# Reordering the first loads of a single-core transformer stack, with a table load and two waits moved

### What does this kernel compute?

```python
def rms_norm(x, g):
    xf = x.astype(jnp.float32)
    y = xf * lax.rsqrt(jnp.mean(xf * xf, axis=-1, keepdims=True) + NORM_EPS)
    return (y * g.astype(jnp.float32)).astype(x.dtype)

def swiglu(x, w_gate, w_up, w_down):
    return (jax.nn.silu(x @ w_gate) * (x @ w_up)) @ w_down

def first_block(x, norm_gains, ffn_w_gate, ffn_w_up, ffn_w_down, ...):
    for layer in range(DEPTH):                       # DEPTH = 2, D_MODEL = 1024, D_FF = 2816
        g = norm_gains[layer]
        f = swiglu(rms_norm(x, g[0]), ffn_w_gate[layer, 0], ffn_w_up[layer, 0], ffn_w_down[layer, 0])
        x = x + 0.5 * rms_norm(f, g[1])
        ...                                          # mixer, second swiglu
    return x
```

### What does the change do?

The loads at the start are issued in another order: the vectors, the first quarter of x, the two weight pieces of the first panel, the other three quarters of x, and the constants. The layer's own load loop then starts at panel 1. ScalarE performs one Sqrt on a value in SBUF as its first instruction, ahead of its wait for the vectors, and waits for it. TensorE no longer waits for the constants at its start but after its first panel; VectorE waits for them before the second layer of the list.

```diff
-        def load_pieces(sp, where, src):
+        def load_pieces(sp, where, src, start=0, count=None):
...
-            panels(sp, where, one)
+            panels(sp, where, one, start, count)
...
         def ffn_sp(sp, idx, b):
-            load_pieces(sp, group(b, "ffn", 0), lambda e, s_: dram["ffn_gu"][idx, e, :, PIECE * s_:PIECE * s_ + PIECE])
+            load_pieces(sp, group(b, "ffn", 0), lambda e, s_: dram["ffn_gu"][idx, e, :, PIECE * s_:PIECE * s_ + PIECE],
+                        int(b["norm"] == 0))
...
         def ffn_pe(pe, n, b):
             g = group(b, "ffn", 0)
             panels(pe, g, lambda p: first_tiles(pe, p, b["norm"], 2), 0, 1)
+            if b["norm"] == 0:
+                pe.wait_ge(S("const_loaded"), 16)
...
             for i in range(DT // 2):
                 sp.dma_start(X[:, 2 * i:2 * i + 2, :], dram["x"][:, 2 * i:2 * i + 2, :]).then_inc(S(f"x_loaded{i}"), 16)
+                if i == 0:
+                    load_pieces(sp, group(plan[0][3], "ffn", 0), lambda e, s_: dram["ffn_gu"][0, e, :, PIECE * s_:PIECE * s_ + PIECE], 0, 1)
             sp.dma_start(CON[:], dram["con"]).then_inc(S("const_loaded"), 16)
...
             act.wait_ge(S("eps_set"), 4)
+            nc.scalar.activation(AS[:, 0, 0:1], eps[:, 1:2], ACT.Sqrt).then_inc(S("table_ready"), 1)
+            act.wait_ge(S("table_ready"), 1)
             act.wait_ge(S("vec_loaded"), 16)
...
             dve.wait_ge(S("half_gains"), 1)
-            dve.wait_ge(S("const_loaded"), 16)
             split_lo(dve, 0, 0, 0)
             split_lo(dve, 1, 0, 1)
             for pos, (kind, idx, n, b) in enumerate(plan):
                 where = group(b, kind, len(GROUPS[kind]) - 1)
+                if pos == 1:
+                    dve.wait_ge(S("const_loaded"), 16)
                 norm_dve(dve, b["norm"], input_gain(kind, idx))
...
         @block.tensor
         def _(pe):
-            pe.wait_ge(S("const_loaded"), 16)
             for pos, (kind, idx, n, b) in enumerate(plan):
```

### What does the profiler show before the change?

How to read it: one execution, slowest core, us unless ns; L and a number is a source line. 1 busy time by engine, 2 the same in 40 slices (tenths; PEclk the granted TensorE clock), 3 DMA queues, 4 the chain that set the end, 5 groups by cost and what they waited for, 6 DMA issues and landing times.

```text
span 3695.2 us, 54759 instructions
## 1 busy us (share of the span) xinstructions
PE 3520.4 (95%) x21540; PEld 2923.2 (79%) x21540; DVE 1977.4 (54%) x2724; ACT 1474.0 (40%) x2212; POOL 20.6 (1%) x38
## 2 busy tenths in 40 slices
PE   7999995799999999999999999999999998989998
PEld 6888775678887888897778888778788896778887
DVE  4442469854434443335754424856677348557753
ACT  3332432243323332335643324655444247454432
POOL 0000000000000000000000000000000000000000
PEclk9999996699999999999999999999999999999999
DMA  3223220022232223222022233012233330222232
GB/s 121 96 95 97 77 74 9 2 80 96 96 94 83 96 96 96 82 91 75 18 80 96 95 97 93 30 40 83 90 100 94 96 97 13 69 81 91 96 98 90
DMA packets 84098, 296.08 MB, mean 80 GB/s; under 512 B 9504, under 2 KB 9504, under 8 KB 83680
## 3 DMA queue, kind: packets, MB, share of 16 engines
q1 hardware_dynamic: 82512, 288.24, 24.4%
q0 software_dynamic: 1424, 5.51, 0.5%
HBM read 291.61 MB, written 2.10 MB: 79 GB/s over the span
## 4 chain that ended last, share of the span: by engine, by line
PE 87%; DVE 7%; ACT 2%; issue 2%; DMA 1%; SPq 0%; DVEq 0%; ACTq 0%
PE PS L254 22%; PE PS L245 22%; PE PS L246 22%; PE PS L343 2%; PE PS L346 2%; PE PS L344 2%; PE PS L996 2%; PE PS L1007 1%; PE PS L1020 1%; PE PS L377 1%; DVE H_LO L470 1%; DVE WK L2556 1%; DVE WLO L221 1%; ACT WHI L217 1%; PE PS L384 1%
## 5 line engine op out<-in xcount | busy, mean ns | idle before, releaser
L245 PE MATMUL PS<-WK_R,WHI 128*128 128x512 f32 (+1 forms) x3680 | 1430.6, 389 | 16.4 <-DVE WLO L221 7.5
L246 PE MATMUL PS<-WK_R,WLO 128*128 128x512 f32 (+1 forms) x3680 | 1425.0, 388 | 0.0
L221 DVE TENSOR_TENSOR WLO<-RAW,WHI 128x1024 fp32r<-128x1024 f32 x563 | 689.0, 1224 | 1203.2 <-ACT WHI L217 1200.6
L217 ACT ACTIVATE WHI<-RAW 128x1024 fp32r<-128x1024 f32 x563 | 596.0, 1059 | 997.2 <-PE PS L254 822.3
L245 PEld LDWEIGHTS PS<-WK_R,WHI 128*128 128x128 f32 x3680 | 692.5, 188 | 168.6 <-issue 23.3
L246 PEld LDWEIGHTS PS<-WK_R,WLO 128*128 128x128 f32 x3680 | 692.5, 188 | 140.7 <-issue 0.7
L254 PE MATMUL PS<-H_LO,WHI 128*128 128x512 f32 x2680 | 673.1, 391 | 4.7 <-DVE H_LO L470 4.5
L254 PEld LDWEIGHTS PS<-H_LO,WHI 128*128 128x128 f32 x2680 | 502.0, 188 | 118.3 <-DVE H_LO L470 15.9
L254 PE MATMUL PS<-HID_LO,WHI 128*128 128x512 f32 x1056 | 263.2, 389 | 0.0
L254 PEld LDWEIGHTS PS<-HID_LO,WHI 128*128 128x128 f32 x1056 | 197.9, 188 | 40.9
L1188 DVE SCALAR_TENSOR_TENSOR SC<-SC,VEC 128x511 f32<-128x511 f32 x176 | 132.2, 751 | 110.5 <-ACT SC L1155 98.6
(11 more groups left out here) (378 smaller groups left out, 3559.0 us busy)
## 6 DMA issues: line engine op xcount, KB each, us to landing
RAW<-in_ffn_gu SPq DMA_DIRECT2D x176, 512.0 KB, 3.4
RAW<-in_f_up SPq DMA_DIRECT2D x88, 512.0 KB, 3.6
RAW<-in_ffn_dn SPq DMA_DIRECT2D x64, 512.0 KB, 3.5
RAW<-in_c_in SPq DMA_DIRECT2D x32, 512.0 KB, 3.4
RAW<-in_f_dn SPq DMA_DIRECT2D x32, 512.0 KB, 3.5
RAW<-in_ffn_dn SPq DMA_DIRECT2D x32, 384.0 KB, 3.1
RAW<-in_a_in SPq DMA_DIRECT2D x22, 512.0 KB, 3.5
RAW<-in_b_out SPq DMA_DIRECT2D x16, 512.0 KB, 3.6
```

What stands on the lines that cost most here:

```text
L217: nc.scalar.activation(WHI[:, slot, :], RAW[:, slot, :], ACT.Copy).then_inc(S("w_hi"), 1)
L221: nc.vector.tensor_tensor(WLO[:, slot, :], RAW[:, slot, :], WHI[:, slot, :].bitcast(F32), ALU.subtract).then_inc(S("w_lo"), 1)
L245: pe.matmul(o, WHI[:, slot, w], hi(k), start=(first and b_ == 0), stop=False)
L246: pe.matmul(o, WLO[:, slot, w], hi(k), start=False, stop=False)
```

### What were the times without the change?

| what | value |
|---|---|
| time, median of 3 runs | 3700.81 us (3695.28 to 3701.74) |
| time of the profiled execution | 3697.01 us |
| its span in the profile | 3695.2 us |
| mean granted TensorE clock | 0.977 |
| PE busy | 3520.4 us (95%) |
| DVE busy | 1977.4 us (54%) |
| ACT busy | 1474.0 us (40%) |
| chain that ended last, by engine | PE 87%, DVE 7%, ACT 2%, issue 2%, DMA 1% |
| VEC load, size | 363.5 KB |
| x loads, size | 4 of 512.0 KB |
| CON load, size | 768.0 KB |
| first weight pieces, size | 2 of 512.0 KB |

### What happened to the run time?

Run time stayed within half a per cent, down by 0.24%.

| what | before | after |
|---|---|---|
| time, median of 9 runs each | 3699.37 us (3695.28 to 3703.41) | 3690.38 us (3688.63 to 3696.04) |
| ratio, 95% interval | | 0.9976 [0.9966, 0.9986] |
| time of the profiled execution | 3697.01 us | 3689.66 us |
| its span | 3695.2 us | 3687.9 us |
| first matmul | 18.86 us | 11.43 us |

The kernel became faster by 9.0 us in the medians, with an interval of 5 to 13 us (0.0014 and 0.0034 of 3699.37). That is 0.24%, and the interval reaches from 0.14% to 0.34%. The two profiled executions differ by 7.3 us in span.

The account below looks back on a forecast made before the run. The prediction took one serial chain (weights land, table load, rounding, remainders) to bound TensorE's start, which moves from 18.86 to about 11.1 us, 7.8 less, passed whole to the end: 3692.8 us, range 3688.5 to 3697.5.

Parts of the forecast that it names:

- Earlier start, earlier end: Whole kernel: TensorE is busy 95% of the span, so an earlier start ends the kernel earlier by the same time; 7.8 us.
- The landing of the pieces: At the start: first x load lands at about 6.3 us, each weight piece takes 1.3, so they land at about 7.6 and 8.9.
- The allowance for an earlier landing: Weight pieces perhaps land 0.7 us earlier, since bytes of later loads were already moving when the first quarter of x had landed.
- The table load: ScalarE, between the weights' landing and the first rounding: the table load leaves the serial chain, 1.28 us less.
- The load that stood before the norm's first root: ScalarE, the later Sqrt table load: probably goes too, off the chain and worth nothing.
- The moved waits: Waits for the constants: no price given; constants land near 14.6 us, ahead of their first use after the first panel.
- The size: Whole kernel: 3692.8 us; faster by over 0.2% (7.4 us) 0.52, within 0.2% 0.44, slower by over 0.2% 0.04.
- The way it could have become slower: Mid-kernel: stretch at granted clock 0.6 lasts some 25 us longer, losing 10 us less 7.8, or 3703 us; slower 0.04.

### Why was the prediction right, and where it was off?

**The main cause.** The kernel is faster by 9.0 us (3699.37 to 3690.38, ratio 0.9976 [0.9966, 0.9986]) because TensorE starts 7.4 us earlier (first matmul at 11.43 instead of 18.86 us) and everything behind it keeps that distance in the two profiles: 7.37 us at 0.4 ms, 7.33 at the output's stores. The start is early because the two weight pieces of the first panel land earlier. ScalarE is released by the first at 7.82 instead of 13.91, 6.1 us less, and another 1.3 us comes from the table load that no longer stands between the landing and the first rounding.

**Earlier start, earlier end: right.** The prediction said that TensorE, busy 95% of the span, would pass the gain on. It did, to 0.1 us in the profiles of the two kernels. In eight profiled executions of six kernels, with first matmuls between 11.43 and 18.86, the way from there to 0.4 ms took between 383.6 and 384.5 us, so this far it is shown. From there to the stores they took 3284.5 to 3288.7 us, in no order of the start; that the two profiles agree to 0.1 us there is luck within this scatter.

**The landing of the pieces: right to 0.2 us in this profile, and too early by up to 1.0 in others.** The prediction's sum was the landing of the first quarter of x (6.3 us) and 1.3 us for each piece, so 7.6 and 8.9, perhaps 0.7 earlier. ScalarE was released at 7.82 and 9.03. The allowance for an earlier landing was wrong in sign: in three more executions with this order ahead of the pieces, the first piece released it at 8.42, 8.52 and 8.59. That the position in the queue is the cause was shown by moving the pieces alone. Behind all of x the first landed at 11.94, later by 1.1 to 1.4 us for each 512 KB load that went ahead (1.37 against this profile's 7.82), and behind the constants too at 14.29; the first matmuls followed at 15.55 and 17.89. The Trainium skill, in "DMA: Bandwidth & Descriptors", section "Queues, rings and completion order", warns that completion is not in the order of issue on an engine's queue, since a load is split over rings that finish on their own. For the first loads of this queue, all of 128 partitions, the trace shows arrivals in the order of issue (in the changed kernel the two pieces at 7.82 and 9.03, the last quarter of x near 12.8, the constants near 14.7), at up to 416 GB/s; what a load of fewer partitions would do, no run here shows.

**The table load: right.** The prediction took 1.28 us off the chain. With that part alone undone, the table load came back at 8.59, right when the first piece landed, and 4.90 us passed from the landing to the first matmul (at 13.49) instead of 3.61: 1.29 us more. The second piece lands 1.2 us behind the first, but it doesn't hide the load, since VectorE's two remainders (2.36 us) run one after the other behind the first rounding. The Trainium skill ("ScalarE: Activation LUTs", section "What ACT_TABLE_LOAD costs") puts a switch of tables at about 1.28 us for the load and 1.38 more for a drain, 2.66 in all. The first number agrees with the trace. The second doesn't show here: the rounding began 0.01 us after the load ended (8.59 + 1.28 = 9.87, next instruction at 9.88), and the whole part was worth 1.29. The load that stood before the norm's first root (at 33.49 in the kernel before) is gone as predicted, and it was off the chain: from the first matmul to 0.4 ms the two kernels take 384.3 us each.

**The moved waits: the step without a term.** The prediction noted that the constants would land near 14.6, ahead of their first use, and they did, at about 14.7. But it gave the moved waits no price, though the new order depends on them. In the kernel before they cost nothing, as the constants had landed at about 12.6, before the weights (13.91). In the new order the constants come last, and a wait for them at the start is then the last to end. With only those waits put back, VectorE sat idle until 15.42 with both pieces rounded at 10.65, the first matmul came at 17.88, and over 12 runs no gain could be measured (ratio 1.0003 [0.9994, 1.0011]). Without the new order, but with the waits moved and the table loaded early, none could be measured either (1.0000 [0.9991, 1.0009], first matmul at 17.89). The parts don't add up: each of the two leaves a start near 17.9, 1.0 us early, and only both together give 7.4. That 1.0 us has two sources: with the waits put back the table load is off the chain, as ScalarE is done at 10.65, and the constants at 15.42 and 2.5 us set the start; in the old order it is the 1.28 of the table load, less a landing that came 0.4 later. Of the two waits VectorE's is the one that binds, since the remainders need 2.4 us after it and TensorE needs them. TensorE's alone would hold the start until the constants have landed, at 14.7 to 15.4, 3 to 4 us later than in the changed kernel; this is an estimate from the landings, and no run has it.

**The size: 3692.8 forecast, 3690.38 measured.** The forecast took 7.8 us off the 3700.81 known then, which gives 3693.0; it says 3692.8. Over nine runs the kernel before took 3699.37, and this alone is 1.4 of the 2.4 us that the forecast was off. The start moved by 7.4 and not by 7.8, so the mechanism explains somewhat less than forecast, and the medians show more, 9.0. The remaining 1.6 us lies inside the interval (5 to 13 us), and no part of the kernel is known to cause it. One and the same kernel (waits put back), profiled twice, reached 0.4 ms at 402.38 and 402.39 and its last stores at 3691.10 and 3687.46. So executions scatter by some us behind the start, and the size of a gain of 0.2% is read better from the position of the first matmul than from two medians. The prediction put 0.52 on a gain of more than 0.2% (7.4 us) and 0.44 on less. The measured 0.24% is above that bound, but its interval starts at 0.14%, and the start's 7.4 us is the bound itself; on which side the result came out is luck.

**The way it could have become slower.** The forecast named a longer stretch at the low clock. Over the window from 500 to 760 us the granted clock was 0.75 in both kernels; the case didn't come.

### What carries over to other kernels?

In a kernel that is bound by TensorE from its first matmul to its end, the time to that matmul is added whole to the total: list what the first matmul needs (here a quarter of x, two weight pieces, a loaded table), and issue in that order, as each 512 KB ahead of it cost 1.1 to 1.4 us. Move the waits with the loads, on every engine in the chain, because a wait that was free in the old order can take back nearly all of the gain in the new one (7.4 us at the first matmul became 1.0). For changes of this size look at landmarks in the trace and how far they moved, and time in many runs, as the scatter of single executions is as large as the gain.

### What did the runs show of the hardware that was not expected?

**TensorE's first matmuls run at the lower clock for a time that differs.** In all traces the first matmuls of 512 columns start 0.43 us apart, which is the 1.2 GHz level, and then 0.23 apart, the 2.4 GHz level. The granted clock in the windows (third number from the end) says 1.00 for both parts, though a window of 2 us has six of these matmuls in the first part and ten in the second. In the changed kernel:

```profile
12.00:14.00 2.00, 2.00 (x6) 1.59 (x5) 1.45 (x3) 2.00 (x4) 0.00 (x0) 1.00 1.01 422
18.00:20.00 2.00, 2.00 (x10) 1.68 (x9) 1.03 (x2) 1.15 (x3) 0.00 (x0) 1.00 0.00 0
```

Its matmuls around the rise, without the weight loads between:

```profile
15.44 0.63 PE L279 MATMUL PS<-WK_R,WLO 128*128 128x512 f32 x1
...
15.86 0.63 PE L278 MATMUL PS<-WK_R,WHI 128*128 128x512 f32 x1
...
16.29 0.48 PE L279 MATMUL PS<-WK_R,WLO 128*128 128x512 f32 x1
...
16.61 0.39 PE L278 MATMUL PS<-WK_R,WHI 128*128 128x512 f32 x1
...
16.83 0.39 PE L279 MATMUL PS<-WK_R,WLO 128*128 128x512 f32 x1
```

The first matmul after the rise starts at 16.61, 5.2 us after the first of all. In the kernel before it is 5.1 us (23.97), so in these two the rise moved along with the start and the comparison isn't touched. With the old order it was 3.6 us in one execution (21.44) and 5.2 in the other (23.10). Half of that difference is 0.8 us, what the first gained on the second between the first matmul and 0.4 ms (383.6 against 384.4). All eight executions fit this: the rise came 3.6 to 5.6 us after the first matmul, and the later it came, the longer was the way to 0.4 ms, from 383.6 to 384.5 us.

**A low stretch late in the kernel scatters too.** The windows from 1720 to 1840 us, in the kernel before and in the one with the waits put back (first execution); columns are length, then busy time of TensorE's matmuls and weight loads, VectorE, ScalarE and GpSimd, then granted clock, DMA share, GB/s:

```profile
1720.00:1840.00 120.00, 108.61 (x887) 83.29 (x886) 85.64 (x192) 74.64 (x189) 0.00 (x0) 0.93 0.07 20
```

```profile
1720.00:1840.00 120.00, 107.38 (x873) 82.37 (x871) 85.46 (x192) 74.50 (x188) 0.00 (x0) 0.91 0.06 19
```

The second has 0.93 - 0.91 = 0.02 less clock over 120 us, 2.4 us, and it is the execution that lost 2.5 us against the kernel before between 0.4 and 2.26 ms (1857.53 against 1855.03). The eight executions fall in line: where this window shows 0.91 the way took 1856.5 and 1857.5 us, where it shows 0.93 it took 1855.0 to 1855.1, and where it shows 0.94 it took 1854.0 to 1854.8. The kernel with the waits put back is in the first group once and in the last once, so the time of the start doesn't set it. What sets the length of such a stretch stays open.

**The same loads land up to 0.8 us apart.** With the same four loads issued at the same times (0.75, 1.21, 1.68 us and the one behind), the first weight piece released ScalarE at 7.82, 8.42, 8.52 and 8.59 us in four executions. The changed kernel's own profile had the earliest, so its 7.4 us at the start is rather the upper end; with 8.5 it would be 6.8. The kernel before had the earliest landing of its order too (13.91, against 14.25 and 14.29 in the two executions with the old order). Between the means, 14.15 and 8.34, and with the table load's 1.28, the start moves by 7.1 us, an estimate from seven executions.
